# Second attention: low halves of the values as 64-column products, shared last peaks, one peak bank

## The edit

The low halves of the values leave the wide value tile, in which they stood with columns of zeros between them, for a tile of their own. Their products with the high halves of the probabilities become 64 columns wide, one key tile of a unit into the lower and the other into the upper 64 partitions of a new bank `fine`. ScalarE copies that bank out once per head, and VectorE adds its two halves to the weighed values, four additions per head pair. The peaks of the last 40 tokens of both heads of a pair are computed with the even head, into partitions 0 to 39 and 64 to 103 of one bank, and reduced together, so an odd head has 8 peak jobs instead of 12. `aux` becomes one bank: each peak product waits for the reduce before it. The points of the peaks are spread anew.

```diff
--- before.py
+++ after.py
@@ -65,7 +65,7 @@
 OWN_FIRST = [min(c * OWN_STEPS, SEQ_S - OWN) for c in range(CORES - 1)] + [0]
 
 
-PEAK_POINTS, ROW_POINT = [i * 3 // 2 for i in range(12)], 21
+PEAK_POINTS, ROW_POINT = [[i * 7 // 4 for i in range(12)], [2 * i for i in range(8)]], 22
 SLOW_POINTS, SLOW_ENDS = (1, 9, 17, 25), (6, 14, 22, 30)
 MASK_TOP = 60000.0
 
@@ -1996,7 +1996,8 @@
     V_CUT = [slice(2 * HD * i - HD * (i % 2), 2 * HD * i - HD * (i % 2) + P) for i in range(QUAD)]
     NORM_BEFORE, GATE_AFTER = 6, 6
 
-    peaks_of = lambda H: [("peak", H, t, c) for c in range(CHUNKS_IN) for t in range(OWN_TILES)]
+    LAST = OWN_TILES - 1
+    peaks_of = lambda H: [("peak", H, t, c) for c in range(CHUNKS_IN) for t in range(OWN_TILES - H % 2)]
     keys_of = lambda j, cs: [("key", j, c) for c in cs]
     values_of = lambda g, ts: [("value", g, t) for t in ts]
 
@@ -2011,7 +2012,8 @@
     for H in range(HEADS):
         plan = []
         if H + 1 < HEADS:
-            plan += list(zip(PEAK_POINTS, PEAK_POINTS, peaks_of(H + 1))) + [(ROW_POINT, ROW_POINT, ("row", H + 1))]
+            points = PEAK_POINTS[(H + 1) % 2]
+            plan += list(zip(points, points, peaks_of(H + 1))) + [(ROW_POINT, ROW_POINT, ("row", H + 1))]
         keys = keys_of(H // 2 + 1, (0, 1, 2) if H % 2 == 0 else (3,)) if H // 2 + 1 < PAIRS else []
         values = values_of(H // QUAD + 1, ((0,), (1, 2, 3), (4,), (5, 6, 7))[H % QUAD]) if H // QUAD + 1 < HEADS // QUAD else []
         plan += zip(SLOW_POINTS, SLOW_ENDS, keys + values)
@@ -2022,7 +2024,8 @@
     SLOW = [job for job in JOBS if job[0] in ("key", "value")]
     QUICK = [job for job in JOBS if job[0] in ("peak", "row")]
     done_at = {job: i + 1 for jobs in (SLOW, QUICK) for i, job in enumerate(jobs)}
-    last_peak = lambda H: ("peak", H, OWN_TILES - 1, CHUNKS_IN - 1)
+    last_peak = lambda H: peaks_of(H)[-1]
+    LAST_AT = [slice(h * HD, h * HD + OWN_ROWS[LAST]) for h in range(2)]
 
     SPLITS = [("w", 0), ("lat", 0), ("lat", 1), ("lat", 2), ("lat", 3), ("w", 2), ("w", 1), ("w", 3)]
     split_until = {("key", c): c + 2 for c in range(4)}
@@ -2034,26 +2037,30 @@
         p_f = sb("p_f", [P, 2, 2, OWN])
         lat_hi, lat_lo = sb("lat_hi", [P, TOK], FP32R), sb("lat_lo", [P, TOK], FP32R)
         kv_hi_w, kv_lo_w = sb("w_hi", [P, 2 * D], FP32R), sb("w_lo", [P, 2 * D], FP32R)
-        v2s = [sb(f"v{g}", [P, NKT, 2, V_COLS], FP16) for g in range(2)]
+        v2s = [sb(f"v{g}", [P, NKT, V_COLS], FP16) for g in range(2)]
+        v_fine = [sb(f"v_fine{g}", [P, NKT, QUAD * HD], FP16) for g in range(2)]
         peaks = sb("peaks", [P, OWN_TILES, TOK // CH])
         peak_rows = sb("peak_rows", [OWN_TILES, 2, P], FP16)
         weighed, sums, recip = sb("weighed", [P, 2, OWN]), sb("sums", [P, 2, OWN]), sb("recip", [P, OWN])
         scores = [ps(f"scores{i}", [P, 2, CH]) for i in range(2)]
+        fine, fine_ps = sb("fine_out", [P, 2, OWN]), ps("fine", [P, CH])
         out_ps = ps("out", [P, CH])
-        aux = [ps(f"aux{i}", [P, CH]) for i in range(2)]
+        aux = ps("aux", [P, CH])
         slow_ps = ps("slow", [P, CH])
 
         ahead_ps = [slow_ps[:]] + [scores[i][:, x] for i in range(2) for x in range(2)]
         bank_of = lambda job: (ahead_ps[(done_at[job] - 1) % 5] if done_at[job] <= AHEAD_SLOW else slow_ps[:]) if job[0] in ("key", "value") \
-            else aux[done_at[job] % 2][:]
+            else aux[:]
         (scores_done, exp_done, lo_done, pv_done, job_mm, job_done, slow_mm, slow_hi, slow_done, top_done, row_in, recips, evacuated, normed,
-         gated, hi_done, lowered, ones_done) = [sem(n) for n in (
-             "scores exp lo pv job_mm job slow_mm slow_hi slow top row_in recips evacuated normed gated hi lowered ones").split()]
+         gated, hi_done, lowered, ones_done, merged) = [sem(n) for n in (
+             "scores exp lo pv job_mm job slow_mm slow_hi slow top row_in recips evacuated normed gated hi lowered ones merged").split()]
         block = ctx.enter_context(nc.Block())
 
         def value_cols(g, pair, part):
 
-            return v2s[g % 2][:, 2 * pair:2 * pair + 2, part].rearrange("p t (c d) -> p t c d", d=HD)[:, :, 0:2 * QUAD - 1:2]
+            if part:
+                return v_fine[g % 2][:, 2 * pair:2 * pair + 2].rearrange("p t (c d) -> p t c d", d=HD)
+            return v2s[g % 2][:, 2 * pair:2 * pair + 2].rearrange("p t (c d) -> p t c d", d=HD)[:, :, 0:2 * QUAD - 1:2]
 
         def split_parts(i):
             kind, c = SPLITS[i]
@@ -2072,7 +2079,7 @@
                 sp.wait_ge(job_done, done_at["row", H])
                 row = PEAK_ROW[H % 2]
                 sp.dma_start(m.q2[row:row + 1, H, 0, 0:2 * P], peak_rows[0:2, H % 2]).then_inc(row_in, 16)
-                sp.dma_start(m.q2[row:row + 1, H, 0, 2 * P:OWN], peak_rows[2:3, H % 2, 0:OWN - 2 * P]).then_inc(row_in, 16)
+                sp.dma_start(m.q2[row:row + 1, H, 0, 2 * P:OWN], peak_rows[2:3, H % 2, LAST_AT[H % 2]]).then_inc(row_in, 16)
             sp.wait_ge(row_in, 32 * HEADS)
 
         @block.tensor
@@ -2086,8 +2093,8 @@
                         pe.wait_ge(slow_done, i - 1)
                     elif i > len(ahead_ps):
                         pe.wait_ge(slow_done, i - len(ahead_ps))
-                elif i > 2:
-                    pe.wait_ge(job_done, i - 2)
+                elif i > 1:
+                    pe.wait_ge(job_done, i - 1)
                 if kind == "key":
                     j, c = at
                     if j == 0:
@@ -2100,7 +2107,7 @@
                     g, pair = at
                     if (g, pair) == (0, 0):
                         pe.wait_ge(lowered, len(SPLITS))
-                        pe.wait_ge(ones_done, 2)
+                        pe.wait_ge(ones_done, 1)
                     cols = slice(D + g * QUAD * HD, D + (g + 1) * QUAD * HD)
                     for x in range(2):
                         rows = slice((2 * pair + x) * P, (2 * pair + x + 1) * P)
@@ -2112,9 +2119,11 @@
                     H, t, c = at
                     if t == 0:
                         pe.wait_ge(slow_done, done_at["key", H // 2, c])
-                    rows, k2 = ROWS_OF[H % 2], m.k2[H // 2 % 2][:, H % 2]
-                    last = nc.tensor.matmul(dst[0:OWN_ROWS[t]], m.q2[rows, H, 0, t * P:t * P + OWN_ROWS[t]], k2[rows, 0, c * CH:(c + 1) * CH],
-                                            start=True, stop=True)
+                    for h in (H % 2,) if t < LAST else range(2):
+                        rows, k2 = ROWS_OF[h], m.k2[H // 2 % 2][:, h]
+                        into = LAST_AT[h] if t == LAST else slice(0, OWN_ROWS[t])
+                        last = nc.tensor.matmul(dst[into], m.q2[rows, H - H % 2 + h, 0, t * P:t * P + OWN_ROWS[t]],
+                                                k2[rows, 0, c * CH:(c + 1) * CH], start=True, stop=True)
                 else:
                     H, = at
                     pe.wait_ge(top_done, H + 1)
@@ -2142,23 +2151,27 @@
 
             def weigh(u, x):
                 H, n = divmod(u, UPH)
-                values = lambda x, part: v2s[H // QUAD % 2][:, 2 * n + x, part, V_CUT[H % QUAD]]
+                values = lambda x: v2s[H // QUAD % 2][:, 2 * n + x, V_CUT[H % QUAD]]
                 if x == 0:
                     if n == 0:
                         if H % QUAD == 0:
                             pe.wait_ge(slow_done, done_at["value", H // QUAD, 7])
                         if H == 0:
-                            pe.wait_ge(ones_done, 4)
+                            pe.wait_ge(ones_done, 2)
 
                         if H:
-                            pe.wait_ge(evacuated, 2 * H)
+                            pe.wait_ge(evacuated, 3 * H - 1)
                     pe.wait_ge(exp_done, 2 * u + 1)
-                for part in range(2):
-                    nc.tensor.matmul(out_ps[:, 0:OWN], values(x, part), p_hi[:, u % 3, x], start=(n == 0 and x == 0 and part == 0), stop=False)
+                nc.tensor.matmul(out_ps[:, 0:OWN], values(x), p_hi[:, u % 3, x], start=(n == 0 and x == 0), stop=False)
                 if x == 1:
+                    if n == 0 and H:
+                        pe.wait_ge(evacuated, 3 * H)
+                    for y in range(2):
+                        nc.tensor.matmul(fine_ps[V_ROWS[y], 0:OWN], v_fine[H // QUAD % 2][:, 2 * n + y, HD * (H % QUAD):HD * (H % QUAD + 1)],
+                                         p_hi[:, u % 3, y], start=(n == 0), stop=(n == UPH - 1))
                     pe.wait_ge(lo_done, u + 1)
                     for y in range(2):
-                        last = nc.tensor.matmul(out_ps[:, 0:OWN], values(y, 0), p_lo[:, u % 3, y], start=False, stop=(n == UPH - 1 and y == 1))
+                        last = nc.tensor.matmul(out_ps[:, 0:OWN], values(y), p_lo[:, u % 3, y], start=False, stop=(n == UPH - 1 and y == 1))
                     last.then_inc(pv_done, 1)
 
             for which in AHEAD:
@@ -2206,10 +2219,13 @@
                 act.wait_ge(pv_done, (H + 1) * UPH)
```

(21 more changed lines are left out.)

## The program it belongs to

```python
def mla(q_lat, kv_lat, k_rope, q_norm_g, w_qb, kv_norm_g, w_kvb):
    q = (rms_norm(q_lat, q_norm_g) @ w_qb).reshape(b, l, MLA_HEADS, MLA_NOPE + MLA_ROPE)
    kv = (rms_norm(kv_lat, kv_norm_g) @ w_kvb).reshape(b, l, MLA_HEADS, MLA_NOPE + MLA_V)
    ...
        s = (jnp.einsum('bqhd,bkhd->bhqk', qn_b, k_nope)
             + jnp.einsum('bqhd,bkd->bhqk', qp_b, k_pe)).astype(jnp.float32)
        p = jax.nn.softmax(s, axis=-1).astype(v.dtype)
        return jnp.einsum('bhqk,bkhd->bqhd', p, v)
```

## The kernel as it stood

| what | us |
|---|---|
| median of three runs (lowest 1791.67, highest 1945.93) | 1793.8 |
| profiled execution | 1810.24 |
| span of its slowest core (core 4; the cores lie between 1778.0 and 1808.4) | 1808.4 |
| second attention on that core | about 1459 to 1754 |
| TensorE busy in the whole span | 1645.4 (91%) |
| VectorE busy | 1141.9 (63%) |
| ScalarE busy | 1008.7 (56%) |
| GpSimd busy | 340.2 (19%) |

### Profiler output for the unedited kernel

One profiled execution on the slowest core, in us unless ns is written; L12 is line 12 of the kernel. 1 busy time (PEld: TensorE's weight loads), 2 busy tenths in 40 slices (PEclk: granted clock), 3 DMA queues, 4 the chain that ended last, 5 costly groups with the idle time before them and its releaser, 6 DMA issues. The chain is left out here.

```text
span 1808.4 us, 30067 instructions; the slowest of 8 cores (1778.0 to 1808.4 us)
## 1 busy us (share of the span) xinstructions
PE 1645.4 (91%) x11224; PEld 1013.2 (56%) x11224; DVE 1141.9 (63%) x2597; ACT 1008.7 (56%) x2164; POOL 340.2 (19%) x322
## 2 busy tenths in 40 slices
PE   5889999999999997999999879996868699999977
PEld 2434344444444454656777658885557466666655
DVE  3656536356645454878998755555866867777734
ACT  3555424545455455877888731122746477777762
POOL 0000000000000002224222000000016545555562
PEclk9888879999999998999999989998979699999998
DMA  9332313232323536788776164442333200000001
GB/s 297 124 117 70 110 54 128 71 128 93 118 70 121 136 98 151 178 186 174 161 159 131 48 214 130 133 140 80 105 127 91 93 1 1 1 1 1 1 25 42
DMA packets 146328, 185.77 MB, mean 103 GB/s; under 512 B 61748, under 2 KB 118196, under 8 KB 141124
## 3 DMA queue, kind: packets, MB, share of 16 engines
q1 hardware_dynamic: 145446, 181.41, 35.7%
q0 software_dynamic: 736, 2.43, 0.4%
HBM read 138.55 MB, written 45.25 MB: 102 GB/s over the span
## 5 line engine op out<-in xcount | busy, mean ns | idle before, releaser
L865 DVE SCALAR_TENSOR_TENSOR pr_x_lo<-hT,mod_x_scale,pr_x_hi 128x512 f16<-128x512 f32 x224 | 167.2, 748 | 222.3 <-ACT pr_x_hi L823 221.7
L823 ACT ACTIVATE pr_x_hi<-hT,mod_x_scale 128x512 f16<-128x512 f32 x224 | 161.9, 733 | 217.1 <-PE pr_ps L783 217.0
L783 PE MATMUL pr_ps<-pr_x_hi,pr_w_hi 128*128 128x512 f16 x672 | 267.2, 398 | 11.0 <-DVE pr_result L860 5.5
L783 PE MATMUL pr_ps<-pr_x_hi,pr_w_lo 128*128 128x512 f16 x672 | 267.1, 397 | 0.0
L783 PE MATMUL pr_ps<-pr_x_lo,pr_w_hi 128*128 128x512 f16 x672 | 267.1, 397 | 0.0
L2236 POOL TENSOR_TENSOR ml_p_lo<-ml_p_f,ml_p_hi 128x592 f16<-128x592 f32 x128 | 167.5, 1310 | 145.9 <-ACT ml_p_f L2202 145.8
L1176 DVE CUSTOM_DVE_ANT_0 lc_biased<-lc_score,lc_table,score_scale 128x385 f32<-128x385 f32 (+3 forms) x248 | 142.0, 573 | 44.8 <-PE lc_score L1093 23.5
L2279 DVE TENSOR_REDUCE ml_peaks<-ml_aux 128x1 f32<-128x512 f32 (+1 forms) x192 | 126.2, 684 | 46.1 <-PE ml_aux L2116 44.3
L1152 ACT ACTIVATE lc_probs<-lc_biased,lc_top 128x385 f32<-128x385 f32 (+3 forms) x256 | 148.2, 579 | 8.2 <-DVE lc_top L1176 6.6
L1146 ACT ACTIVATE lc_probsT<-lc_probsT_ps 128x384 f32<-128x384 f32 (+1 forms) x256 | 120.2, 469 | 46.5 <-PE lc_probsT_ps L1105 43.0
L1125 PE MATMUL lc_out<-lc_probsT,lc_v 128*64 128x64 f32 (+1 forms) x2880 | 141.8, 232 | 3.3 <-issue 3.2
(11 more groups left out here) (301 smaller groups left out, 3576.3 us busy)
## 6 DMA issues: line engine op xcount, KB each, us to landing
late_w<-in_ada_w SPq DMA_DIRECT2D x32, 512.0 KB, 3.8
pr_w_raw<-in_ev_w SPq DMA_DIRECT2D x6, 2048.0 KB, 9.1
st_x<-in_x SPq DMA_DIRECT2D x4, 2048.0 KB, 22.8
st_mod_w<-in_ada_w SPq DMA_DIRECT2D x4, 2048.0 KB, 18.6
lc_k<-na_k_dram SPq DMA_DIRECT2D x16, 512.0 KB, 11.9
lc_v<-na_v_dram SPq DMA_DIRECT2D x64, 128.0 KB, 5.4
o_raw<-mixT SPq DMA_DIRECT2D x16, 512.0 KB, 4.8
o_x<-in_x SPq DMA_DIRECT2D x16, 512.0 KB, 3.5
```

What stands on the lines that cost most here:

```text
L783: last = nc.tensor.matmul(ps[e % BANKS][:, 0:width(n, f)], lhsT, rhs, start=(k == 0 and i == 0), stop=(k == KT - 1 and i == 2))
L823: nc.scalar.activation(hi, src, ACT.Copy, scale=scale).then_inc(hi_done, 1)
L865: nc.vector.scalar_tensor_tensor(lo, src, scale, hi, ALU.mult, ALU.subtract).then_inc(lo_done, 1)
```

## Expected

TensorE was taken to set the pace in the 295 us second attention, its queue's changes reaching the end almost whole. Terms 11 - 14 + 16 + 3 + 2 = +18 us on 1793.8 gave 1812 us, range 1783 to 1838.

## On the chip

Run time went up by 2.6%.

The changed kernel took 1839.26 us (median; the undisturbed runs lie between 1837.02 and 1840.96). Against the kernel before on the same chip the ratio is 1.0255, 95% interval 1.0224 to 1.0287: slower by about 46 us, where +18 us was forecast with a range up to 1838 us.

The account below looks back on a forecast made before the run.

Parts of the forecast that it names:

- The single bank: Second attention: a peak product can't start until the previous reduce ends, 1.1 us after that peak's product; put at +16 us.
- Copy and additions: ScalarE's third evacuation per head costs about 3 us; on VectorE four additions per pair take back half the saved reduces' relief.
- Going narrow and back: TensorE's low products: changing width costs about 0.2 us, so a pair takes 0.33 us instead of 0.25, +11 us over 128 units.
- Shared last peaks: TensorE in the second attention: 32 of 64 narrow peak products, 0.43 us each, fall away, -14 us.
- The tail: End of the kernel: the longer tail of the last pair costs about 2 us.
- The way to the other side: Narrow pairs without toll, peaks seldom waiting: 16 us of low products and 14 of peaks saved against 10 new, 1774 us.

## Looking back

### Why the prediction was wrong

The direction held and the size did not: +18 us was forecast, +46 us came (ratio 1.0255, interval 1.0224 to 1.0287), and 1839 us lies just outside the range. The main cause of the slowdown is the single bank for the peaks. With the second bank put back and the work of the change otherwise kept (the low products then go into the bank of the wide ones), the stretch of the attention units fell from 332.0 to 298.2 us, against 294.5 before the change; with wide low products the same step costs 278.2 to 312.3 us. The bank is thus worth 34 us in the units either way, and 7.5 to 8.6 us more ahead of them.

- **The single bank, forecast +16 us, measured about +41 us: the term that failed.** The mechanism was the one forecast, a peak product that can't start before the reduce of the last one ends, and the forecast had put product and reduce at 1.1 us; the shortest step between two peak products is 1.16 us with one bank, 0.60 with two. But the +16 us was put down without adding up the order. With two banks and wide products 95 of 142 steps in the units are shorter than 1.16 us, and taking each up to that floor already makes 20.8 us. The forecast also said that vector work for keys and values makes it worse, and gave that no size of its own: thirteen times key work of 1.51 us on VectorE stands in front of a reduce and stretches the step by another 0.98 us, 12.8 us together, and with smaller gains and losses elsewhere this side comes to 13.0 us. And the peaks ahead of the units, with little other work in between, were not named in it: on core 7, with wide products, the eleven steps between the first twelve grew from 11.6 to 18.0 us. A small part came by way of the clock, which the forecast didn't have: in the changed kernel it was at half for 3.4 to 10.4 us of the units, by the spread of the cores some 2 us of time.
- **Copy and additions, forecast +3 us, measured +9.4 us in the units: mis-sized, and by another way than forecast.** I had put it on ScalarE's third copy per head. With copy and additions left out, and two banks, the units took 288.8 us instead of 298.2. The trace shows VectorE: four additions in a row take 2.49 us, the value read behind them is late, and TensorE stands for the bank of the key and value projections, 9.0 us of weight loads' waiting in five places, at which 8.3 of the 9.4 us arise. The two were not left out one by one, so the additions' part rests on the trace. The forecast had seen the additions only as VectorE time that takes back half of what the saved reduces give; by the medians, 32 additions at 0.46 us against 32 reduces at 0.69, it is two thirds, and a burst in front of a read is not paid for by time saved elsewhere.
- **Going narrow and back, forecast +11 us, measured +10.6 us (288.8 against 278.2 us of units, two banks, narrow and wide low products, neither with copy and additions).** Two 64-column products do run at once, 0.32 us for both, but the pair with its two changes of width takes 0.35 us of TensorE's queue where two wide products take 0.25. The forecast had 0.33 for the pair, which over 128 units is 10.2 us and not the 11 it wrote. The change's own aim, halving the low products' time, therefore turned into a loss even without the bank.
- **Shared last peaks, forecast -14 us, measured -16.3 us together with the new points** (294.5 to 278.2 us of units, two banks and wide products); the two were not parted. By themselves they would have been a gain, 17.5 us over the three stretches.
- **The tail, forecast +2 us, measured +2.5 us** (54.9 to 57.4 us); with copy and additions left out it is 55.3 us.
- **The way to the other side**, a kernel of 1774 us by narrow pairs that change width at no cost and peaks that seldom wait, failed at both of its conditions.

In the units the four steps from the kernel before to the changed one, sharing, width, copy with additions, bank, are -16.3 + 10.6 + 9.4 + 33.8 = +37.5 us. They follow one another from kernel to kernel, so that they reach the measured difference is no test; the test is that the bank alone, with wide products, costs 34.1 us. With +6.3 us ahead and +2.5 us in the tail it is 46.3 us.

### What to carry to other kernels

Before a double buffer is given up on the engine that sets the pace, write down for every step of its order how much work lies between two uses of the buffer, and sum the shortfalls against the chain of producer and reader; here that alone gives 20.8 us. Then look for places where another job of the reader comes in between: here key work of 1.51 us added 0.98 us to a step. A single pair of narrow products between wide ones loses, since the change of width and back costs 0.2 us here, more than the 0.125 us that the pairing of one unit saves; several pairs in a row would share that cost, which no run here tried. And extra work on an engine with spare time still costs if it comes in one burst ahead of a read that frees a buffer.

### What the runs showed of the hardware

Two 40-column products of different depth, 98 and 128 rows, also run at once when their outputs lie in different halves of a bank: 0.40 us for both, where one took 0.39 in the kernel before. That is what lets the last peaks be shared. An addition of 64 x 296 fp32 elements takes 0.46 us on VectorE (median of 32), as much as the multiplication over 128 x 296 (0.47): half the partitions save nothing here. The first of four additions took 1.0 us in six of eight bursts with two banks, which makes their 2.49 us; why is not shown. And waits can have a second price: in the units of the changed kernel the granted clock fell to half for 3.4 us once or twice on every core, each time within 2 us of the end of a wait of 1.4 to 1.7 us for a peak reduce. Most such waits brought no fall, and in the units of the kernels with two banks there was none.
